# A streaming-encoder block on 8 cores: the expert-routing matrices of four tokens made by two wide f16 instructions instead of twelve narrow ones

**Profile.** One profiled execution on the slowest core, in us unless ns is written; L12 is line 12 of the kernel. 1 busy time (PEld: TensorE's weight loads), 2 busy tenths in 40 slices (PEclk: granted clock), 3 DMA queues, 4 the chain that ended last, 5 costly groups with the idle time before them and its releaser, 6 DMA issues.

```text
span 865.3 us, 9470 instructions; the slowest of 8 cores (848.4 to 865.4 us)
## 1 busy us (share of the span) xinstructions
PE 724.5 (84%) x3316; PEld 590.2 (68%) x3316; DVE 752.3 (87%) x1190; ACT 484.4 (56%) x603; POOL 433.6 (50%) x176
## 2 busy tenths in 40 slices
PE   5996694999997899677877777677699999999995
PEld 5996674788885676455756565556588888677774
DVE  2879699554668899999699999999996999999996
ACT  2436554543945864545555556555565666666663
POOL 2364986510365796865555555455443334333331
PEclk9887686789998999887677778867788889999999
DMA  8988571200259888775745465455579999999891
GB/s 264 336 285 234 177 235 57 97 1 1 99 183 302 281 284 290 262 242 195 242 155 190 173 205 200 161 184 198 189 219 317 341 308 306 314 312 302 316 311 64
DMA packets 28639, 191.05 MB, mean 221 GB/s; under 512 B 3336, under 2 KB 3592, under 8 KB 6960
## 3 DMA queue, kind: packets, MB, share of 16 engines
q1 hardware_dynamic: 28592, 190.45, 66.2%
HBM read 189.92 MB, written 0.52 MB: 220 GB/s over the span
## 4 chain that ended last, share of the span: by engine, by line
DVE 68%; PE 14%; ACT 5%; issue 4%; DMA 4%; POOL 4%; SPq 1%; DVEq 0%; ACTq 0%
DVE rest_part L419 25%; DVE hot L1548 13%; DVE hot L1546 7%; DVE conv L1263 6%; DMA wkv<-wkv 2%; PE ps L539 2%; POOL xall_lo L1174 2%; PE ps L534 2%; PE ps L535 2%; DVE a_lo L1564 2%; DVE weighed L1558 2%; PE ps L566 2%; PE ps L568 2%; PE ps L567 2%; ACT hi_part L911 2%
## 5 line engine op out<-in xcount | busy, mean ns | idle before, releaser
L419 POOL TENSOR_TENSOR rest_part<-ring,hi_part 128x1024 fp32r<-128x1024 f32 x144 | 372.7, 2608 | 354.0 <-ACT hi_part L911 353.9
L911 ACT ACTIVATE hi_part<-ring 128x1024 fp32r<-128x1024 f32 x302 | 298.8, 1051 | 44.1 <-PE ps L539 23.4
L419 DVE TENSOR_TENSOR rest_part<-ring,hi_part 128x1024 fp32r<-128x1024 f32 x158 | 294.6, 1890 | 16.2 <-ACT hi_part L911 15.7
L1548 DVE TENSOR_SCALAR hot<-iota,selT 128x128 f16<-128x128 f16 x256 | 126.2, 532 | 0.0
L534 PE MATMUL ps<-hi_part,x_hi 128*128 128x512 f32 x268 | 125.7, 469 | 0.1
L535 PE MATMUL ps<-hi_part,x_lo 128*128 128x512 f32 x268 | 120.7, 450 | 0.0
L539 PE MATMUL ps<-rest_part,x_hi 128*128 128x512 f32 x268 | 98.2, 452 | 21.4 <-DVE rest_part L419 19.6
L534 PE MATMUL ps<-hi_part,a_hi 128*128 128x512 f32 x256 | 107.2, 419 | 0.0
L535 PE MATMUL ps<-hi_part,a_lo 128*128 128x512 f32 x256 | 104.2, 407 | 0.0
L539 PE MATMUL ps<-rest_part,a_hi 128*128 128x512 f32 x256 | 85.2, 416 | 12.0 <-DVE rest_part L419 12.0
L539 PEld LDWEIGHTS ps<-rest_part,x_hi 128*128 128x128 f32 x268 | 59.3, 226 | 40.5 <-DVE rest_part L419 24.1
(11 more groups left out here) (250 smaller groups left out, 1116.3 us busy)
## 6 DMA issues: line engine op xcount, KB each, us to landing
ring<-utab SPq DMA_DIRECT2D x64, 1024.0 KB, 5.7
ring<-vtab SPq DMA_DIRECT2D x64, 1024.0 KB, 6.9
ring<-wfront SPq DMA_DIRECT2D x35, 1024.0 KB, 9.1
xall<-xall SPq DMA_DIRECT2D x8, 512.0 KB, 20.2
xtok<-xtok SPq DMA_DIRECT2D x8, 512.0 KB, 8.3
wkv<-wkv SPq DMA_DIRECT2D x1, 1280.0 KB, 21.5
ring<-wfront SPq DMA_DIRECT2D x2, 512.0 KB, 8.6
wq<-wq SPq DMA_DIRECT2D x1, 1024.0 KB, 17.5
```

Source lines behind the costliest of these rows:

```text
L419: eng.tensor_tensor(rest_part[place], ring[place], hi_place(q), ALU.subtract).then_inc(S["lo_" + lo_engine(q)], 1)
L911: fn(hi_place(q), ring[:, s % RING, q % 2], ACT.Copy).then_inc(S["hi_ready"], 1)
L1548: ins = dv.tensor_scalar(hot1[:, i % 2, part, t, :], iota16[:], selT[:, 0, tok:tok + 1], selT[:, 2 + part, tok:tok + 1], ALU.is_equal, ALU ...
```

**Old kernel.**

| | us |
|---|---|
| median of 3 runs | 866.64 (863.52 to 872.83) |
| span of the profiled execution, slowest core | 865.3 |
| spans of the 8 cores | 848.4 to 865.4 |
| busy in the span: PE, DVE, ACT, POOL | 724.5, 752.3, 484.4, 433.6 |
| DVE one-hots, lines 1546 and 1548 (first to last start) | 423.9 to 634.6 |

**Task.**

```
q = (xb @ w_q).reshape(128, 8, 2, 128)
sc = einsum("thcd,hckd->thck", q, sub_keys)       # scores of 128 keys, twice
s1, i1 = top_k(sc[:, :, 0], 16); s2, i2 = top_k(sc[:, :, 1], 16)
cand = s1[..., :, None] + s2[..., None, :]         # 256 pairs of each head
top_s, pos = top_k(cand, 16)
idx = i1 * 128 + i2 at pos                         # 8 heads x 16 picks of 16384 experts
g = softmax(top_s)
act = gelu(einsum("thkd,td->thk", u_tab[idx], xb)) * g
out = einsum("thk,thkd->td", act, v_tab[idx])
```

**Modification.** The one-hots of a job are now two instructions over all four tokens, with the token as the innermost dimension. The first compares a table of key numbers, repeated for the four tokens (`iota4`), with both key numbers of each token: 2x128x4 = 1024 f16 results of a partition. The second multiplies the one-hot of the first key by the two weight parts: again 1024. The second reads what the first wrote, so `link` stands between them. `selT` is f16 instead of f32, so that every operand has two bytes. PE reads the same matrices, now with a step of four elements (8 bytes) between the columns.

```
-    hot1 = at("hot1", [P, 2, 2, G_TOK, P], 207, f16)
-    hot2 = at("hot2", [P, 2, G_TOK, P], 211, f16)
-    iota16 = at("iota16", [P, P], 213, f16)
+    hot = at("hot", [P, 2, 2, P, G_TOK], 203, f16)
+    hot_weight = at("hot_weight", [P, 2, 2, P, G_TOK], 207, f16)
+    iota4 = at("iota4", [P, P, G_TOK], 211, f16)
...
-    selT = at("selT", [P, 4, P], 215)
+    selT = at("selT", [P, 4, P], 215, f16)
...
-                            last = mm(ps[:, 5 + i % 3, t * P:(t + 1) * P], hot2[:, i % 2, t, :], hot1[:, i % 2, part, t, :],
-                                      start=part == 0, stop=part == 1)
+                            last = mm(ps[:, 5 + i % 3, t * P:(t + 1) * P], hot[:, i % 2, 1, :, t],
+                                      hot_weight[:, i % 2, part, :, t], start=part == 0, stop=part == 1)
...
-            dv.tensor_copy(iota16[:], iota)
+            dv.tensor_copy(iota4[:], iota.unsqueeze(2).to_broadcast([P, P, G_TOK]))
...
         def one_hot(i):
+            toks = slice(G_TOK * i, G_TOK * (i + 1))
+            wide = [P, 2, P, G_TOK]
             if i >= 2:
                 wait_job(v, "g", i - 2)
-            for t in range(G_TOK):
-                tok = G_TOK * i + t
-                dv.tensor_scalar(hot2[:, i % 2, t, :], iota16[:], selT[:, 1, tok:tok + 1], None, ALU.is_equal)
-                for part in range(2):
-                    ins = dv.tensor_scalar(hot1[:, i % 2, part, t, :], iota16[:], selT[:, 0, tok:tok + 1],
-                                           selT[:, 2 + part, tok:tok + 1], ALU.is_equal, ALU.mult)
-            ins.then_inc(S["hot_ready"], 1)
+            link(dv.tensor_tensor(hot[:, i % 2], iota4[:].unsqueeze(1).to_broadcast(wide),
+                                  selT[:, 0:2, toks].unsqueeze(2).to_broadcast(wide), ALU.is_equal))
+            dv.tensor_tensor(hot_weight[:, i % 2], hot[:, i % 2, 0:1].to_broadcast(wide),
+                             selT[:, 2:4, toks].unsqueeze(2).to_broadcast(wide), ALU.mult).then_inc(S["hot_ready"], 1)
```

**Estimate beforehand.** DVE, taking turns with POOL, was taken to bound the one-hots' stage: 42 + 33 + 114 - 6 = 183 us for 211, less 1 to 2 us of idle turns, 27 saved: 866.6 - 27 = 839.6, rounded 839; range 822 to 861.

**After the run.** Run time went down by 3.2%.

The changed kernel takes 840.52 us (median of 4 runs, 837.28 to 845.51) against 867.01 us (863.52 to 872.83): a ratio of 0.9679, 95% interval 0.9613 to 0.9745, so 3.2% faster. The forecast was 839. The profiled execution has a span of 834.3 us on its slowest core, where that of before had 865.3. In some executions of any of these kernels the cores of one die run slower at a lower granted clock; medians here are over all runs, ratios and their intervals over the undisturbed ones alone.

What follows compares the result with a forecast made beforehand.

Steps and rivals of the forecast that it cites:

- The bound: One-hots' stage, 211 us: DVE sets the pace, its busy time being its own work plus turns with POOL.
- The wide instruction at 0.60 and 0.68 us, the link 0.04: DVE's two instructions a job: 0.68 + 0.04 + 0.60 = 1.32 us, saving 36 us of DVE's own work.
- The turns: One-hots' stage: DVE and POOL alternate, one instruction each; POOL's 114 us add to DVE's work.
- 48 x 0.12 = 6 us of overlap instead of 14: One-hots' stage: each wide instruction hides about 0.12 us behind POOL, so 6 us come off the stage's sum.
- rival A: Wide instructions run an element at a time: both slow 873 to 879 us, 10%; one slow 856, 5%.
- The 1 to 2 us of idle turns: One-hots' stage: new waits between engines cost 1 to 2 us, leaving 27 us saved.
- the 183 of the forecast: Length of the one-hots' stage after the change: 42 + 33 + 114 - 6 = 183 us, 28 less than 211.
- the 838 of the sum: Span of the profiled execution: 865.3 - 27 = 838 us, with the median of runs 1.3 above the span.
- PE's operands: PE's matmul job in the one-hots' stage: columns 8 bytes apart cost nothing, a job stays at 0.42 us.
- Rival B: PE's 8-byte step makes a job 1.84 us instead of 0.42, so PE takes over: 860 us, 8%.
- C: One-hots' stage: wide instructions take no turns with POOL, PE becomes the bound: 810 to 825 us, 8%.
- D: One-hots' stage: the wait moves to a chain through PE, ACT and POOL, stage 193 us: 846 to 853, 17%.

Runs made afterwards that it cites:

- narrow_dve_rests: Kernel before the change, with the rests of panels from 12 on in the one-hots' stage moved from POOL to DVE: 818.39 us, ratio 0.9423.
- wide_f32_sel: Changed kernel with selT, one operand of each wide instruction, in f32 again: 871.0 us, ratio to before 1.0002.
- token_outer: Changed kernel with the token as an outer dimension, one-hots dense for PE, token number repeated innermost: 869.37 us, ratio to before 0.9985.
- half_width: Changed kernel with each wide instruction cut in two of 512 elements, PE's step still 8 bytes: 845.9 us, ratio to before 0.9687.
- pairs: Changed kernel with one-hots by pairs of tokens, four 512-element instructions a job, PE's step 4 bytes, POOL's rests kept: 841.15 us, ratio to before 0.9674.
- dense_moving_dve: Changed kernel with one-hots' stage rests on DVE from panel 12, and PE's streamed operand written dense: 913.59 us, ratio to before 1.051.
- pairs_dve: Changed kernel with one-hots by pairs of tokens (step 4 bytes) and one-hots' stage rests on DVE from panel 12: 791.58 us, ratio to before 0.9083.

**Why the prediction was right, and where it was not.**

**The bound.** Right. DVE's busy time in the stage was a sum of its own work and POOL's turns. `narrow_dve_rests` shows it in the kernel before: take POOL's 114 us away and give DVE its rests, some 51 us (45 x 1.135 between the first and the last one-hot), and the stage falls from 211 to 160.

**The wide instruction at 0.60 and 0.68 us, the link 0.04.** Right, by rows: a job of 1.32. `wide_f32_sel` and `token_outer` show that it is the rate of two 16-bit elements for one, and what switches it off. The Trainium skill (Vector Engine (DVE) Microarchitecture Reference, section on performance modes) states both conditions: every operand has two bytes, and each runs along its innermost dimension over more than one element at a step of one. The two runs agree, 1.21 us where one condition is broken and 0.69 where none is.

**The turns.** The mechanism was right: one DVE instruction of full length for one of POOL. The term "48 x 0.12 = 6 us of overlap instead of 14" was mis-sized. DVE's own work of 42 + 28 x 1.135 = 74 us and POOL's 114 make 188, and 178 were measured: an overlap of 10. With the f32 operand 76 + 33 + 114 = 223 and 206.5 measured: 16. Part of it is POOL working while DVE waits, which the changed kernel shows (9.0 and 4.7 us of waits) and which costs nothing; for the run with the f32 operand, where DVE was busy 205.76 of 208 us, where the 16 us come from is not settled. For this reason rival A, priced at 873 to 879, came out level with before in `wide_f32_sel` and `token_outer`, not slower.

**The 1 to 2 us of idle turns** were the wrong sign: DVE did come to wait, for ACT's rounding and for PE's jobs, but POOL used that time. The stage was 5 us shorter than the 183 of the forecast, and more with its idle turns. The span was 834.3 against the 838 of the sum, but the median lies 6.2 above that span and not 1.3, as the profiled execution was the fastest of the four. These two errors cancel, and the time came out 1.5 us above the forecast: that it is so near was partly luck, and less than the spread of the runs.

**PE's operands.** "I cost this at nothing" was wrong as a price: 0.43 us a job at the full clock, 12 to 14 us in all. Rival B had the mechanism, with four times the dense time where the runs show double. Its effect on the time was small, as PE still waited for one-hots: perhaps 5 us of the stage by `half_width` and `pairs`, and nothing that the times can tell. The Trainium skill (Advanced Engine Details and Errata, section on memory cachelines) asks for two accesses to a line of 16 bytes; a step of 8 bytes gives two, and yet the streamed operand ran at half speed at the full clock (0.86 us for 0.43). A step of 4 bytes ran at full speed (0.43). The measurement decides.

**C and D.** C is out: wide instructions of 2.8 us beside POOL. D is out as a loss: the stage was 178 and not 193.

**What to carry to other kernels.**

Busy time of DVE beside a working POOL is not work: take the shortest duration of each instruction, sum both engines' own times, and ask whether the helper's 2.35 us buys more than the 1.135 us that DVE would need for the same thing. Wide 16-bit instructions with two tensor inputs gain by their rate, so look that no operand is f32 and none repeats a single element innermost; merging instructions that then run at the f32 rate gained nothing here. A layout made for DVE is paid on PE or in the writes, and most of the price shows only when PE becomes the bound. To tell which engine bounds a stage, compare its length over cores with different granted clocks: where DVE was the bound it was 159.5 us on all of them, where PE was it went from 128 to 142.

**What the runs showed of the hardware that I had not expected.**

- A tensor_tensor that writes f16 with a step of 256 bytes takes 4.7 us for 1024 elements, 4.6 ns each, against 0.69 us with dense writes, and 1.21 us dense with one f32 operand.
- A 128-column f16 matmul that streams its operand at a step of 8 bytes takes 0.108 us from start to start (0.86 / 8), and 0.053 dense or at a step of 4 bytes, all at a granted clock of 1.00. The step of the weights costs nothing (0.053, `dense_moving_dve`).
- The price of that step depends on the granted clock. A job of eight takes 0.85 to 0.88 us with it, at clocks of 0.50 (`half_width`), 0.81 and 1.00 alike; dense or by 4 bytes (`before`, `pairs`, `pairs_dve`) it takes 0.77 us at 0.50, 0.48 to 0.51 at 0.81 and 0.42 to 0.45 at 1.00. So times of matmuls are to be compared at the same granted clock.
